# Output weights copied to DRAM as bf16, two row loads moved, and the first head's chain in two token units

**Trace summary.** How to read it: one execution, slowest core, us unless ns; L and a number is a source line. 1 busy time by engine, 2 the same in 40 slices (tenths; PEclk the granted TensorE clock), 3 DMA queues, 4 the chain that set the end, 5 groups by cost and what they waited for, 6 DMA issues and landing times.

```text
span 2047.0 us, 34734 instructions; the slowest of 8 cores (2033.4 to 2047.0 us)
## 1 busy us (share of the span) xinstructions
PE 1643.4 (80%) x10464; PEld 865.4 (42%) x10464; DVE 1511.4 (74%) x1957; ACT 1363.9 (67%) x1711; POOL 388.9 (19%) x732
## 2 busy tenths in 40 slices
PE   2768888988898878898888489878778787876787
PEld 0335555545554455555554344433223232322333
DVE  2736777767867677677786646648999999997887
ACT  2744667576666667676676323369999999998722
POOL 1001222212221122212222300002242423313000
PEclk9679999999999989999999599898989898888889
DMA  9311332133221222112110866332132132314337
GB/s 199 102 21 32 59 58 41 31 69 59 49 47 34 50 39 36 20 34 49 39 32 13 170 192 207 139 37 31 21 50 33 24 49 32 52 16 151 97 102 212
DMA packets 124686, 139.65 MB, mean 68 GB/s; under 512 B 100036, under 2 KB 100164, under 8 KB 120406
## 3 DMA queue, kind: packets, MB, share of 16 engines
q0 software_dynamic: 42208, 54.53, 17.3%
q1 hardware_dynamic: 79224, 74.50, 12.8%
q10 hardware_dynamic: 3072, 8.39, 1.3%
HBM read 160.01 MB, written 36.11 MB: 96 GB/s over the span
## 4 chain that ended last, share of the span: by engine, by line
PE 37%; issue 22%; ACT 18%; DVE 18%; DMA 2%; POOLq 2%; POOL 1%; DVEq 1%; ACTq 0%; SPq 0%
PE ps L725 18%; PE ps L621 6%; PE ps L663 5%; DVE arena L1736 4%; ACT arena L1153 2%; DVE arena L1571 2%; ACT L1121 2%; ACT arena L1320 2%; DVE arena L1658 2%; ACT arena L1323 2%; POOLq L456 2%; ACT arena L1159 2%; DMA arena<-o 1%; ACT arena L1160 1%; DVE arena L1496 1%
## 5 line engine op out<-in xcount | busy, mean ns | idle before, releaser
L725 PE MATMUL ps<-arena 128*128 128x512 bf16 (+1 forms) x2560 | 558.6, 371 | 51.2 <-ACT arena L1121 49.4
L725 PEld LDWEIGHTS ps<-arena 128*128 128x128 bf16 x2560 | 245.7, 100 | 309.8 <-issue 104.4
L504 POOL TENSOR_SCALAR arena<-arena,small 128x128 bf16<-128x128 f32 x544 | 190.6, 371 | 558.8 <-DVE arena L1496 304.1
L979 PE MATMUL ps<-arena 128*128 128x512 bf16 (+1 forms) x640 | 176.7, 396 | 55.8 <-ACT arena L1282 50.7
L920 PE MATMUL ps<-arena 128*128 128x512 bf16 (+1 forms) x640 | 156.6, 413 | 67.5 <-DVE arena L1663 64.5
L1130 ACT ACTIVATE arena<-ps 128x512 f32<-128x512 f32 (+1 forms) x160 | 86.8, 552 | 171.7 <-PE ps L725 169.4
L1282 ACT ACTIVATE arena<-ps,rgvh 128x512 f32<-128x512 f32 (+1 forms) x320 | 180.3, 657 | 10.7 <-PE ps L979 7.0
L740 PE MATMUL ps<-arena 128*128 128x256 bf16 x1152 | 146.9, 284 | 36.4 <-DVE arena L1504 36.4
L1496 DVE SCALAR_TENSOR_TENSOR arena<-arena,small,ps 128x128 f32<-128x128 f32 x512 | 144.4, 342 | 38.5 <-PE ps L772 35.2
L1512 DVE TENSOR_TENSOR arena<-ps,mask 128x512 bf16<-128x512 f32 x144 | 93.1, 683 | 92.3 <-PE ps L798 92.1
L621 PE MATMUL ps<-arena 128*128 128x512 bf16 x576 | 129.1, 384 | 16.9 <-DMA arena<-o 16.9
(11 more groups left out here) (175 smaller groups left out, 3202.6 us busy)
## 6 DMA issues: line engine op xcount, KB each, us to landing
arena<-hgw POOLq DMA_DIRECT2D x16, 1024.0 KB, 8.5
arena<-adaw POOLq DMA_DIRECT2D x12, 1024.0 KB, 9.2
arena<-x SPq DMA_DIRECT2D x4, 2048.0 KB, 35.3
arena<-rgw POOLq DMA_DIRECT2D x32, 256.0 KB, 6.8
arena<-x SPq DMA_DIRECT2D x16, 512.0 KB, 5.1
x<-arena SPq DMA_DIRECT2D x16, 512.0 KB, 3.0
arena<-x SPq DMA_DIRECT2D x64, 128.0 KB, 3.7
out<-arena ACTq DMA_DIRECT2D x64, 128.0 KB, 2.6
```

Source lines behind the costliest of these rows:

```text
L504: e.tensor_scalar(out=Sbf[di][:, n, :], in0=Tst[di][(j - 1) % 4], scalar1=RV[d][:, n:n + 1], scalar2=1.0, op0=ALU.mult, op1=ALU.mult).then ...
L725: mm = e.matmul(pb[k % 2][:, 0:sz], lhsT=wq[:, kc, i * 128:(i + 1) * 128], rhs=hT0[:, kc, s0:s0 + sz], start=(kc == 0), stop=(kc == 7))
L979: mm = e.matmul(PU[u % 3][:, 0:sz], lhsT=axb[hh % 2][:, (axi * 2 + d) * 2 + ic, ao * 128:(ao + 1) * 128], rhs=xcb[hh % 2][:, ic, s0:s0 + s ...
```

**Starting point.**

| | before |
|---|---|
| three timed runs, us | 2133.46 median (2047.5 to 2177.91) |
| profiled execution, us | 2048.58 |
| its span (slowest core, core 5), us | 2047.0 |
| spans of the eight cores, us | 2033.4 to 2047.0 |
| mean granted TensorE clock of that core | 0.910 |
| TensorE busy | 1643.4 us, 80% |
| VectorE busy | 1511.4 us, 74% |
| ScalarE busy | 1363.9 us, 67% |
| GpSimd busy | 388.9 us, 19% |
| TensorE's wait for the value copy (L740 <- L1504), between 100 and 1160 us | 36.4 us, 15 times |
| middle stage, first to last product of L621 | 1182.2 to 1316.0 us |

**Reference program.**

```python
h  = (_rms(x, norm_g[i]) * (1.0 + scale[:, None]) + shift[:, None]).astype(x.dtype)
...
# mixer of layer 0
q, v, zf, zb, g = jnp.split(hh @ w_in, 5, axis=-1)
q = jax.nn.silu(q.astype(F32))
def forget(z):
    f = lb + (1.0 - lb) * jax.nn.sigmoid(z.astype(F32))
    return _heads(jnp.log(f)), _heads(1.0 - f)
...
b = jnp.cumsum(gc, axis=2)      # within chunks of 64 tokens, forward and backward
...
o = _rms(o.transpose(0, 2, 1, 3), norm_g.reshape(H, V)).reshape(B, T, H * V)
o = o * jax.nn.silu(g.astype(F32))
return o.astype(w_out.dtype) @ w_out
...
x = (x + gate[:, None] * y).astype(x.dtype)
```

**Patch.** Both output weights are now written to DRAM as bf16 by GpSimd's queue, three slices of 128 rows in each of the steps 0 to 9 and two in step 10 (before: one slice of `rgwo` in each of 16 steps, and `hgwo` converted while it was loaded into `wo0`). SyncE's queue loads `wo0` from its copy, behind the last projection and the last value unit. `gate1` and `fng` are loaded in the middle stage, behind the loads of tile 4. In step -1, the value units use four PSUM banks (2, 4, 5, 6), four of them stand between the last projections, and ScalarE and VectorE run the chain of the first token unit ahead of that of the second. The diff is whole but for lines of context.

```diff
...
     o1_d = dt("o1", [16, 128, 16, 128], BF16, kind="Internal").ap()
     wo1b_d = dt("wo1b", [128, 16, D], BF16, kind="Internal").ap()
+    wo0b_d = dt("wo0b", [128, 16, D], BF16, kind="Internal").ap()
 
     AW = 51200
...
 
         def sp_fin_rows(e):
+            e.wait_ge(p_pj, 20 * NH)
+            e.wait_ge(p_v, 72)
+            e.wait_ge(wb_cast, 16 * 32)
+            for half in range(2):
+                e.dma_start(out=wo0[:, half * 8:(half + 1) * 8, :], in_=wo0b_d[:, half * 8:(half + 1) * 8, :]).then_inc(ld_wo0, 16)
             e.wait_ge(v_K, 8 * NH)
             e.wait_ge(v_Q, 8 * NH)
             e.wait_ge(v_ex, 8 * NH)
-            e.wait_ge(p_v, 72)
-            e.wait_ge(p_pj, 20 * NH)
             e.wait_ge(st_fr, 32)
             rows = [(frow_d[3, 1:2], gate0[1]), (frow_d[3, 0:1], gate0[0])]
             for r in (1, 0):
                 rows += [(frow_d[1, r:r + 1], gs1[r]), (frow_d[0, r:r + 1], sh1[r])]
-            rows += [(frow_d[2, 0:1], gate1), (rows_d[:, ROW_FNG:ROW_FNG + 1024], fng)]
             for src, dst in rows:
                 e.dma_start(out=dst, in_=src[0].partition_broadcast(128)).then_inc(ld_fin, 16)
+
+        def sp_late_rows(e):
+            e.dma_start(out=gate1, in_=frow_d[2, 0].partition_broadcast(128)).then_inc(ld_fin, 16)
+            e.dma_start(out=fng, in_=rows_d[0, ROW_FNG:ROW_FNG + 1024].partition_broadcast(128)).then_inc(ld_fin, 16)
 
         def o_out(h):
...
                         e.wait_ge(st_ox[j % 4], 16 * ((j - 6) // 4 + 1))
                 e.dma_start(out=x0[j % 4], in_=src_rows(j)).then_inc(ld_ox[j % 4], 16)
+                if j == 4:
+                    sp_late_rows(e)
                 if j >= 3:
                     sp_store0(e, j - 1)
...
             load_ot1(e, 5)
             e.wait_ge(r_un, g_unit(NCT - 1) + 4)
-            e.wait_ge(wb_cast, 16 * 16)
+            e.wait_ge(wb_cast, 16 * 32)
             for half in range(2):
                 e.dma_start(out=wo1[:, half * 8:(half + 1) * 8, :], in_=wo1b_d[:, half * 8:(half + 1) * 8, :]).then_inc(ld_wo1, 16)
...
             e.dma_start(out=wmod, in_=adaw_d[L, nb]).then_inc(ld_wm, 16)
 
-        def load_wo0(e):
-            e.wait_ge(p_pj, 20 * NH)
-            e.wait_ge(p_v, 72)
-            for half in range(2):
-                e.dma_start(out=wo0[:, half * 8:(half + 1) * 8, :], in_=hgwo_d[:, half * 8:(half + 1) * 8, :]).then_inc(ld_wo0, 16)
-
-        def cast_wo1(e, c):
-            e.dma_start(out=wo1b_d[:, c, :], in_=rgwo_d[:, c, :]).then_inc(wb_cast, 16)
+        def cast_wo(e, c):
+            src, dst = (hgwo_d, wo0b_d) if c < 16 else (rgwo_d, wo1b_d)
+            e.dma_start(out=dst[:, c % 16, :], in_=src[:, c % 16, :]).then_inc(wb_cast, 16)
 
         def load_wq(e, h):
...
                     load_wq(e, hp + 1)
                 if ha >= 0:
-                    cast_wo1(e, ha)
+                    for c in range(3 * ha, min(3 * ha + 3, 32)):
+                        cast_wo(e, c)
                 if hp < NH:
                     pool_rates(e, hp)
                 if s % 2 == 1 and (s + 3) // 2 < 8:
                     load_wv(e, (s + 3) // 2)
-                if s == NH - 2:
-                    load_wo0(e)
 
         def load_wx(e, c):
...
             mm.then_inc(p_pj, 1)
 
+        def v_bank(k):
+            return pb[(2, 4, 5, 6)[k % 4]] if k < 9 else pb[2]
+
         def pe_v(e, g, u, wm):
             k = 9 * g + u
             if u == 0:
                 e.wait_ge(ld_wv, 16 * (g + 1))
-            if k > 0:
-                e.wait_ge(v_v, k)
+            if k > 3:
+                e.wait_ge(v_v, k if k >= 9 else k - 3)
             if wm > 0:
                 e.wait_ge(v_wm, wm)
+            if 0 < k < 9:
+                e.wait_ge(n_ev, 18)
             for cc in range(2):
                 n = 2 * u + cc
                 for kc in range(8):
-                    mm = e.matmul(pb[2][:, cc * 256:(cc + 1) * 256], lhsT=hT0[:, kc, n * 128:(n + 1) * 128], rhs=wv[:, kc, :],
+                    mm = e.matmul(v_bank(k)[:, cc * 256:(cc + 1) * 256], lhsT=hT0[:, kc, n * 128:(n + 1) * 128], rhs=wv[:, kc, :],
                                   start=(kc == 0), stop=(kc == 7))
             mm.then_inc(p_v, 1)
...
             bk = pb[6 + q % 2]
             if q == 0:
+                e.wait_ge(v_v, 9)
                 e.wait_ge(v_Q, 8 * h + 8)
                 e.wait_ge(v_K, 8 * h + 8)
...
                         pe_proj(e, hp, t // 4, t % 4)
                     if ha < 0:
+                        if t in (13, 15, 17, 18):
+                            pe_v(e, 0, (13, 15, 17, 18).index(t), 0)
                         continue
                     if t in KT_AT:
...
                         pe_wm(e, ha)
                 if ha < 0:
-                    for g, u in vu:
-                        pe_v(e, g, u, 0)
+                    for u in range(4, 9):
+                        pe_v(e, 0, u, 0)
                     continue
                 pe_M(e, ha, 8)
...
                         act_evict(e, hp, t // 4, t % 4)
                     if ha < 0:
+                        if t == 12:
+                            act_ln(e, 0, 0)
+                        if t == 16:
+                            act_exp(e, 0, 0)
                         continue
                     if t == 7 and hp < NH:
...
                         act_kt(e, ha, KT_AT.index(t))
                 if ha < 0:
-                    act_ln(e, hp, 0)
                     act_ln(e, hp, 1)
-                    act_exp(e, hp, 0)
                     act_exp(e, hp, 1)
                     act_rates(e, hp)
...
 
         def dve_mid(e):
-            e.wait_ge(ld_fin, 128)
+            e.wait_ge(ld_fin, 96)
             for j in range(19):
                 if j < 18:
...
 
         def dve_out1(e):
+            e.wait_ge(ld_fin, 128)
             for i in range(16):
                 xo = x1s[i % 8]
...
             if g >= 2:
                 e.wait_ge(p_o, 5 * (2 * g - 2))
-            e.tensor_copy(out=vT[g % 2][:, 2 * u:2 * u + 2, :], in_=pb[2].rearrange("p (c v) -> p c v", v=256)).then_inc(v_v, 1)
+            e.tensor_copy(out=vT[g % 2][:, 2 * u:2 * u + 2, :], in_=v_bank(k).rearrange("p (c v) -> p c v", v=256)).then_inc(v_v, 1)
 
         def dve_mask(e, h, bi):
...
                     dve_scan(e, hp, 0)
                     dve_ends(e, hp, 0)
+                    dve_v(e, 0, 0)
+                    dve_v(e, 0, 1)
+                    dve_QK(e, hp, 0)
+                    for u in range(2, 6):
+                        dve_v(e, 0, u)
                     dve_scan(e, hp, 1)
                     dve_ends(e, hp, 1)
-                    for g, u in vu:
-                        dve_v(e, g, u)
-                    dve_QK(e, hp, 0)
+                    for u in range(6, 9):
+                        dve_v(e, 0, u)
                     dve_QK(e, hp, 1)
                     continue
...
```

**Predicted.** The prediction saw two places act around the first layer's sixteen heads: the first head's chain (19 us) and TensorE's idle time before the middle stage (17 us). Casts counted nothing; 2048 - 36 = 2012 us, between 1998 and 2036.

**Outcome.** New time over old: 0.9874, so faster.

| | before | changed |
|---|---|---|
| timed runs, us | 2090.48 median (2043.59 to 2177.91, 4 runs) | 2020.61 median (2015.34 to 2022.79, 4 runs, the profiled one among them) |
| ratio to before | | 0.9874, 95% interval 0.9838 to 0.9911 |
| profiled execution, us | 2048.58 | 2015.34 |
| span of the slowest core, us | 2047.0 (core 5) | 2013.8 (core 1) |
| mean of the eight spans, us | 2039.5 | 2010.9 |

The median of before contains runs in which one die ran at a lower clock; the ratio leaves them out, and at the 2043.59 and 2047.5 us of the other two it stands for 26 us less, its interval for 18 to 33 us.

What follows compares the result with a forecast made beforehand.

Steps and rivals of the forecast that it cites:

- first head's chain: Start of the first layer's heads: value units stop alternating with copies, first unit's logarithm starts at 112 us; 19 us less.
- weight load: Before the middle stage: first tile of o is there when TensorE is free, removing its 16.90 us idle; 17 us less.
- three reasons: For the idle time before the middle stage: half the bytes, issue right behind the last projection, six rows; together 17 us.
- six rows in place of eight: Before the middle stage: fewer rows ahead of the first tile of o help gain the 17 us; no size of its own.
- The casts: GpSimd's queue in the heads: thirty-two casts in eleven heads, each landing 9.2 us after issue, cost nothing.
- The rival: Eleven heads each wait in full for two additional casts: 202 us on top, 2214 us; chance of slower 0.04.

**Why the prediction was right and where it was wrong.**

The forecast was 2012 us, 36 us less than before, as a sum of 19 us from the first head's chain, 17 us from the weight load ahead of the middle stage, and nothing for all else. The kernel took 2020.6 us, at a ratio of 0.9874 (0.9838 to 0.9911), which is 26 us less (18 to 33 by the interval): faster, inside the stated range of 1998 to 2036 us, but by less than the sum. The main cause of the gain is that TensorE waits no longer in two places: the mean of the eight cores lost 18.0 us in the first head's chain and 15.5 us ahead of the middle stage. The main cause of the miss is a stall inside the middle stage, +6.4 us, for which the sum had no term.

**The first head's chain, forecast 19 us: right.** It measured 18.0 us (59.0 to 41.0). The prediction gave as the reason that value units no longer alternate with their copies and that the first unit's logarithm starts early, and put ScalarE's table load for head 1 at about 147 us; it came at 147.77. With the four PSUM banks alone the chain lost 14.0 us, with the new order alone 4.8 us. So the banks are the larger part by far. The new order has a price that the sum of the prediction contained: exponentials of the first unit stand ahead of the last projection reads, and two more table loads; the second unit's logarithm moved from inside the pair at 122.24 us to 133.44 us.

**The weight load, forecast 17 us: nearly right in size, wrong in one of its three reasons.** It measured 15.5 us in the mean of the cores; the 16.90 us of the forecast were those of core 5 alone (11.8 to 18.8 us over the eight). The first tile of `o` stood on SyncE's queue behind modulation rows, which themselves landed 28.6 us after issue before and 9.9 us after the change. I gave half the bytes, an earlier issue and two rows less as reasons. With all eight rows back ahead of the stage, the stretch stayed at 12.4 us, and the kernel took 2012.7 us: the two rows had no part in the gain. With the f32 load only issued earlier, behind the last projection instead of behind the rates of the last head, the stretch fell by 10.4 us (to between 13.7 and 20.7 us on the single cores) and the kernel's ratio to before was 0.9935, without any copy in DRAM. With the copy and all rows as before, it fell by 15.7 us. So the time of the issue is worth about two thirds of the stretch, and half the bytes with the other queue the rest; these two were not separated. The prediction had named the three reasons side by side, without a size for any of them.

**The two rows in their new place, forecast nothing: the step that failed.** The prediction counted "six rows in place of eight" as a gain and did not ask what follows the two rows where they went. They are issued behind the loads of tile 4, 1 MB together, on the queue that brings a tile of `o` every 7.35 us; they landed 10.0 and 13.0 us after issue, and the tile issued 5 us behind them landed after 12.1 us, where the median of such a load is 4.9 us. TensorE stood still for 4.74 us on the slowest core (2.5 to 6.3 us over the eight), and then ran its next products at half clock. The stage took 141.0 us instead of 134.6. With the two rows behind the last store, and nothing else changed, it took 134.4 us and the kernel 2014.7 us; with them ahead of the stage it took 135.1 us and the kernel 2012.7 us. The changed kernel took 2020.6 us, but it did not run beside these two, and the kernel before was some 8 us slower beside them than beside it, so the 6.6 and 5.9 us of the stage are the firmer numbers. That the stage starts some 33 us earlier is the same in all three, so it is not the reason. The rows are needed only in the last stage of the kernel, so either place was free. The Trainium skill says in "DMA: Bandwidth & Descriptors", section "Two DMAs through the same engine are not ordered", that descriptors within one queue of one DMA engine start in order, though an earlier one need not have finished writing when a later one completes. The trace agrees as far as it goes: the tile issued behind the rows landed after them, and with no rows ahead of it the same tile was in time. While the tile was under way the DMA engines' busy share was 1.01 and then 0.91, so how much of its delay is the order in the queue and how much the engines' load was not separated.

**The casts, forecast nothing: right.** The heads took 983.3 us with three casts in each of eleven heads and 982.8 us before; over all eight kernels it was 981.6 to 983.5 us in the four without the additional casts and 983.3 to 983.7 us in the four with them, so they cost about 1 us, and not clear of the spread. A single cast did land later (12.6 to 13.2 us after issue instead of 9.2), but it had time: a head lasts over 60 us. The rival, every additional cast waited for in full with 202 us on top, did not come about.

**The baseline.** The forecast took its 36 us from the profiled run of before. By the eight cores' means, the sum comes to -0.6 - 18.0 + 0.5 - 15.5 + 6.4 - 1.5 = -28.6 us. The slowest core alone fell by 33.2 us: core 5 of before lay 7.5 us above the mean of its eight (1.9 at the start, 1.9 in the first chain, 3.3 in the heads), core 1 of the changed kernel only 2.9 above its own. The -1.5 us of the second layer are not explained by the change; over all kernels that stretch was 729.9 to 735.6 us.

**What to carry to other kernels.**

A transfer that is taken out of one queue position has to be followed to the new one: look at what is issued right behind it, and how often that is needed; here a load that is needed only much later stalled nothing when it stood behind the last transfer of the stage, or ahead of the stage. Before a load is made smaller, look at when it is issued and what the issuing engine waits for ahead of it: here moving the issue in front of one wait gave two thirds of what the copy in DRAM gave ahead of the stage. Where a producer and a copy alternate on one PSUM bank, try more banks before a new order of the work: here they gave 14.0 us, and the order 4.8 us. Both effects can be read from one bracket, the wait ahead of each unit.

**What the runs showed of the hardware.**

A short stall costs more than its length. Busy time by engine, granted clock (PEclk, 1.00 is 2.4 GHz and 0.50 is 1.2 GHz) and DMA of core 1 of the changed kernel, at the start of the middle stage and in four stretches around the stall; "x" is the number of instructions:

```profile
core 1: us, PE busy (x) PEld busy (x) DVE busy (x) ACT busy (x) POOL busy (x), PEclk, DMA share, GB/s
1142.50:1155.30 12.80, 12.76 (x60) 5.80 (x61) 2.73 (x5) 1.27 (x3) 0.00 (x0) 1.00 1.09 200
1173.50:1180.60 7.10, 7.10 (x36) 3.30 (x37) 3.27 (x4) 2.01 (x5) 0.00 (x0) 1.00 1.01 157
1180.60:1185.76 5.16, 0.42 (x9) 0.28 (x7) 3.80 (x4) 2.47 (x5) 0.00 (x0) 0.89 0.91 274
1185.76:1189.00 3.24, 3.24 (x8) 1.16 (x9) 0.00 (x0) 0.00 (x0) 0.00 (x0) 0.50 1.02 410
...
1196.00:1202.80 6.80, 6.80 (x34) 3.05 (x32) 4.90 (x6) 2.49 (x5) 0.00 (x0) 1.00 0.63 222
```

TensorE had 0.42 us of work in the 5.16 us from 1180.60, and was granted half the clock in the stretch from 1185.76: 8 products in 3.24 us, against 34 in 6.80 us in the last (products cut by an edge are counted in both). So the 32 products behind the stall took 9.87 us instead of the 7.07 us that they take elsewhere in the stage: 2.8 us on top of 4.74. The Trainium skill, "TensorE: Matmul & The Clock Gate", section "Wait — 56ns, not 53.3ns?", gives a start-to-start time of 426.7 ns at the lower clock and 215.7 ns at the higher one for 512 columns; from the first of the 32 products at 1164.23 to the next instruction at 1171.14 are 6.91 us, 216 ns each, which agrees with the second.

The other side of it shows at the start of the stage. Before, TensorE came out of an idle time of 16.90 us; the chain of waits there:

```profile
1182.18 14.90 PE ps L621 x58
```

and the same line in the chain of the changed kernel:

```profile
1142.54 12.69 PE ps L624 x58
```

The same 58 products took 14.90 us behind the wait and 12.69 us without it: before, the granted clock was 0.50 in the first 3.3 us of the stage, and in the changed kernel it was 1.00 from its first product on. In the mean of the cores these 2.2 us do not show. With the two rows behind the last store the stage took 134.4 us, and before the change 134.6 us. The stage that starts early has small waits for tiles of `o`, 0.8 to 1.9 us each on five of its eight cores, where before had one of 1.03 us on one core; what else takes the rest back is open. So the stall cost the changed kernel 6.6 us in the mean (141.0 against 134.4 us). On core 1 it cost more: the three steps from the products at 1164.23 to those at 1195.91 us take 31.7 us, and the same three with the rows behind the last store take 23.1 us, where the pace of 7.35 us gives 22.1.
